# A hybrid decoder layer on eight cores: four PSUM banks in turn for the feed-forward, two for the ring, and a re-cut plan

**Profiler page.** One profiled execution on the slowest core, in us unless ns is written; L12 is line 12 of the kernel. 1 busy time (PEld: TensorE's weight loads), 2 busy tenths in 40 slices (PEclk: granted clock), 3 DMA queues, 4 the chain that ended last, 5 costly groups with the idle time before them and its releaser, 6 DMA issues.

```text
span 1889.8 us, 25974 instructions; the slowest of 8 cores (1878.7 to 1889.8 us)
## 1 busy us (share of the span) xinstructions
PE 1575.2 (83%) x7128; PEld 657.9 (35%) x7128; DVE 1137.3 (60%) x1786; ACT 932.7 (49%) x1736; POOL 543.4 (29%) x698
## 2 busy tenths in 40 slices
PE   3699788898899786876998899878977988678798
PEld 1244333343333333322343334323323333213343
DVE  1432578557766666686768666886656777432331
ACT  1211344554566655546677674456476777632110
POOL 3313424333322334423223332322223210003211
PEclk9899999989999898888999999898998999859899
DMA  6899657793769646446876577355783565708397
GB/s 150 132 140 174 133 89 110 137 187 68 123 120 155 103 83 132 76 82 119 165 126 111 99 140 140 60 91 105 143 162 60 95 110 97 162 9 136 61 152 155
DMA packets 63354, 221.69 MB, mean 117 GB/s; under 512 B 7152, under 2 KB 7408, under 8 KB 63216
## 3 DMA queue, kind: packets, MB, share of 16 engines
q0 software_dynamic: 53712, 186.34, 60.1%
q1 hardware_dynamic: 9504, 33.70, 5.3%
HBM read 389.55 MB, written 16.78 MB: 215 GB/s over the span
## 4 chain that ended last, share of the span: by engine, by line
PE 48%; DVE 20%; ACT 12%; issue 10%; DMA 5%; POOL 4%; DVEq 1%; ACTq 0%; SPq 0%; POOLq 0%
PE pp L539 10%; PE pp L523 10%; PE pp L511 10%; ACT maskb L837 4%; PE pp L680 4%; DVE sc L1094 3%; PE pp L592 2%; DVE rcp L1157 2%; PE pp L697 2%; DMA fw<-ffn_down 2%; DMA xs<-x 2%; PE pp L660 2%; DVE maskb L1124 2%; ACT R L828 2%; PE pp L670 2%
## 5 line engine op out<-in xcount | busy, mean ns | idle before, releaser
L523 PE MATMUL pp<-hT,fw 128*128 128x512 bf16 x1408 | 363.1, 397 | 75.8 <-DVE th L952 75.5
L511 PE MATMUL pp<-hT,fw 128*128 128x512 bf16 x1408 | 364.3, 398 | 30.8 <-DVE gT L959 15.6
L539 PE MATMUL pp<-gT,fw 128*128 128x512 bf16 x1408 | 336.4, 391 | 17.8 <-DVE gT L959 10.1
L828 ACT ACTIVATE R<-pp,wabs 128x512 f32<-128x512 f32 (+3 forms) x320 | 186.9, 620 | 180.4 <-DVE sc L1094 81.6
L1094 DVE SCALAR_TENSOR_TENSOR sc<-R,wsgn,sc 128x512 f32<-128x512 f32 (+3 forms) x280 | 217.3, 776 | 73.2 <-ACT R L828 54.7
L837 ACT ACTIVATE maskb<-sc,sm 128x384 bf16<-128x384 f32 (+13 forms) x154 | 201.0, 1305 | 45.9 <-DVE sm L1130 44.0
L1210 POOL DMA_DIRECT2D fw<-ffn_up x176 | 98.0, 557 | 434.2 <-PE pp L523 392.3
L523 PEld LDWEIGHTS pp<-hT,fw 128*128 128x128 bf16 x1408 | 135.0, 101 | 252.0 <-issue 120.7
L749 ACT ACTIVATE th<-pp 128x512 f32<-128x512 f32 x176 | 104.4, 594 | 239.2 <-PE pp L511 238.7
L952 DVE SCALAR_TENSOR_TENSOR th<-th,pp 128x512 f32<-128x512 f32 x176 | 120.4, 684 | 148.5 <-ACT th L749 147.9
L511 PEld LDWEIGHTS pp<-hT,fw 128*128 128x128 bf16 x1408 | 136.3, 101 | 208.8 <-issue 73.1
(11 more groups left out here) (166 smaller groups left out, 2002.0 us busy)
## 6 DMA issues: line engine op xcount, KB each, us to landing
fw<-ffn_up POOLq DMA_DIRECT2D x176, 512.0 KB, 6.6
fw<-ffn_down POOLq DMA_DIRECT2D x88, 512.0 KB, 7.0
mw<-mix_w POOLq DMA_DIRECT2D x64, 384.0 KB, 6.3
mw<-mix_w POOLq DMA_DIRECT2D x40, 512.0 KB, 7.2
xs<-x SPq DMA_DIRECT2D x32, 512.0 KB, 9.4
x<-xs SPq DMA_DIRECT2D x16, 512.0 KB, 8.8
out<-xs SPq DMA_DIRECT2D x16, 512.0 KB, 5.5
mw<-mix_w POOLq DMA_DIRECT2D x4, 400.0 KB, 6.3
```

Source lines behind the costliest of these rows:

```text
L511: mm = e.matmul(bank(b), lhsT=wv[:, c, :], rhs=hT[:, c, :], start=c == 0, stop=c == 7)
L523: mm = e.matmul(bank(b), lhsT=wv[:, c, :], rhs=hT[:, c, :], start=c == 0, stop=c == 7)
L539: mm = e.matmul(bank(b), lhsT=fslot[i % FW_SLOTS][:, q % 16 * 128:q % 16 * 128 + 128], rhs=gT[:, f, :], start=f == 0, stop=f == 21)
L828: e.activation(out=Rr[hp][:, 0:n], in_=bank(b, n), func=AF.Relu, scale=wabs[:, t, 2 * j + hp:2 * j + hp + 1]).then_inc(a_s, 1)
```

**Old kernel.**

- times of three runs: 1888.57, 1959.51, 2009.38 us
- profiled execution: 1891.32 us, span of its slowest core 1889.8 us
- spans of the eight cores: 1878.7 to 1889.8 us
- mean granted TensorE clock: 0.925 to 0.929 of full speed
- VectorE, ScalarE, GpSimd busy: 1137.3, 932.7, 543.4 us
- chain that ended last, by engine: PE 48%, DVE 20%, ACT 12%, issue 10%, DMA 5%, POOL 4%

**Task.**

```python
def swiglu(h, w1, w3, w2):
    return (jax.nn.silu(h @ w1) * (h @ w3)) @ w2
# SEQ 2048, D_MODEL 1024, D_FF 2816, 8 heads of 64, one shared key/value head, top 256 keys
x = x + 0.5 * swiglu(rms_norm(x, ffn1_norm[l]), ffn1_w1[l], ffn1_w3[l], ffn1_w2[l])
z = rms_norm(x, mix_norm[l]) @ w_in[l]     # q, k, v, qi, ki, wi, u, g_attn, g_pool
y_attn = dsa_attention(q, k, v, qi, ki, wi, topk)
    # score[t,s] = sum_h wi[t,h] * relu(qi[t,h] . ki[s]), causal; the 256 largest keys are kept,
    # softmax attention over them
y_pool = multiscale_pool(u, pool_w[l], pool_b[l], pool_scale[l])
merged = (jax.nn.sigmoid(g_attn) * (y_attn @ proj_attn[l])
          + jax.nn.sigmoid(g_pool) * (y_pool @ proj_pool[l]))
x = x + merged @ w_out[l]
x = x + 0.5 * swiglu(rms_norm(x, ffn2_norm[l]), ffn2_w1[l], ffn2_w3[l], ffn2_w2[l])
```

**Modification.** The feed-forward takes banks 0 to 3 in turn; the ring has banks 4 and 5, and also 6 and 7 while no tile is attending. The up-projection's activation becomes Silu (one VectorE operation fewer per step) where the plan has had ScalarE away from the exponential for 6 us, else Tanh as before. The plan adds 0.3 us to most steps that end on another engine than TensorE, other needs and durations, and splits long VectorE steps (the normalized activations, the sine tables, the keys, the bracket, the end of a tile) into pieces. A third buffer R is added. The sums of squares of the first block move from GpSimd to VectorE, the second weight load waits for the second piece of x, and the load of x's second chunk comes later.

```diff
-RING = (3, 4, 5)
+RING = (4, 5)
+F_BANKS = 4
...
+    SLACK = 0.3
...
                     if f == 0:
-                        need += [("ft", fb, half)]
-                    if half == 0 and n:
-                        need += [("u3", n - 1, 0)]
-                    parts = [("pe", 4 * MM)] + ([("act", 0.6), ("dve", 0.72)] if half else [])
+                        need += [("ft", fb, j) for j in range(4 * half, 4 * half + 4)]
+                    if half == 0 and n >= 2:
+                        need += [("u1", n - 2, 1)]
+                    parts = [("pe", 4 * MM)] + ([("silu", 0.6)] if half else [])
...
-                yield need, ("fs", fb, j), [("act", 0.62)] + ([("pool", 1.3)] if j else []), None
+                yield need, ("fs", fb, j), [("act", 0.62)] + ([("pool", 1.35) if fb else ("dve", 0.72)] if j else []), None
...
-        yield [("u3", 4, 1)], ("tab",), [("dve", 16.0), ("act", 3.0)], None
-        yield [], ("xl", 1), [], None
+        for i in range(21):
+            yield [("u3", 3 + i // 2, 1)], ("tab", i), [("dve", 0.8)], None
+        yield [], ("tab", 21), [("act", 3.8)], None
+        yield [("u3", 15, 1)], ("xl", 1), [], None
...
+                ring = banks[0][1] + (() if attending else (6, 7))
...
+        if what[0] == "qk":
+            attending.add(next(t for t in range(NT) if what[1] < keys_before(t + 1)))
+            if table != "exp":
+                free["act"] += 1.3
+            table, since = "exp", now
+        if parts and parts[-1][0] == "silu":
+
+            if table == "exp" and now - since > 6.0:
+                table = "silu"
+                free["act"] += 1.3
+            silu[what[1]] = table == "silu"
+            parts = parts[:-1] + [("act", 0.6)] + ([] if table == "silu" else [("dve", 0.72)])
...
+        if parts and parts[-1][0] != "pe" and what[0] not in ("cn", "br"):
+            when += SLACK
+            for z in b:
+                bank_free[z] += SLACK
...
-                    b = (52 * fb + 2 * f) % 3
+                    b = (52 * fb + 2 * f) % F_BANKS
...
-                        busy[b] = (v_u, n + 1)
+                        busy[b] = (a_th, n + 1) if SILU[n] else (v_u, n + 1 - sum(SILU[m] for m in range(n)))
...
-                        if no >= 1:
-                            e.wait_ge(v_s, 2 * no - 1 + hp)
-                        e.activation(out=Rr[hp][:, 0:n], in_=bank(b, n), func=AF.Relu, scale=wabs[:, t, 2 * j + hp:2 * j + hp + 1]).then_inc(a_s, 1)
+                        r = 2 * no + hp
+                        if r >= 3:
+                            e.wait_ge(v_s, r - 2)
+                        e.activation(out=Rr[r % 3][:, 0:n], in_=bank(b, n), func=AF.Relu, scale=wabs[:, t, 2 * j + hp:2 * j + hp + 1]).then_inc(a_s, 1)
...
+                    if SILU[n]:
+                        e.wait_ge(a_th, n + 1)
+                        e.scalar_tensor_tensor(out=gT[:, n % 22, :], in0=th[n % 2], scalar=2.0, in1=u3, op0=ALU.mult, op1=ALU.mult).then_inc(v_g, 1)
...
+                    if i == 1:
+                        e.wait_ge(d_x[1], 16)
```

More of the change, by code:

```diff
@@ L69, in make_plan @@
     free = {"pe": 0.0, "act": 0.0, "dve": 0.0, "pool": 0.0}
-    bank_free = {b: 0.0 for b in RING}
+    bank_free = {b: 0.0 for b in RING + (6, 7)}
+    attending = set()
     order = []
     MM = 0.22
+    SLACK = 0.3
     def load_fw(i):
@@ L100, in ffn @@
                     parts = [("pe", 4 * MM)] + ([("dve", 0.72)] if half else [])
-                    yield [], ("u3", n, half), parts, None
+                    yield ([("u3", n - 2, 1)] if n >= 2 and half == 0 else []), ("u3", n, half), parts, None
                 i = 33 * fb + f + FW_SLOTS
@@ L142, in mix_in @@
             yield [("mr", c)], ("mb", c), [("pe", 1.5), ("act", 0.62)], ((1, RING), 1)
-            for half in range(2):
+            for j in range(8):
                 need = [("mb", c)] + ([("wo", c - 2, 7)] if c >= 2 else [])
-                yield need, ("mt", c, half), [("dve", 2.9)], None
+                yield need, ("mt", c, j), [("dve", 0.73)], None
             if c in (0, 2):
@@ L209, in search @@
             span = (t + 1) * 128
-            yield [("tile", t)], ("br", t), [("dve", span * 0.0021 + 1.4 if t >= 2 else 0.2)], None
+            yield [("tile", t)], ("br", t, 0), [("dve", span * 0.00105 + 0.5 if t >= 2 else 0.2)], None
+            if t >= 2:
+                yield [], ("br", t, 1), [("dve", span * 0.00105 + 1.0)], None
             turned = [("mx", t - 1, len(mask_units(t - 1)) - 1)] if t else []
@@ L269, in make_plan @@
     done["xl", 0] = 12.0
+    table, since = "silu", 0.0
+    silu = {}
     makers = [scores, mix_q, search, mix_in, ffn_norm, merge, attend_qk, attend_pv, mask_turn, mix_pool, ffn]
@@ L286, in make_plan @@
             need, what, parts, banks = th[1]
+            done["o banks",] = max(bank_free[6], bank_free[7])
             if any(k not in done for k in need):
@@ L291, in make_plan @@
             if banks:
-                b = tuple(sorted(sorted(banks[0][1], key=lambda z: max(bank_free[z], held.get(z, 0.0)))[:banks[0][0]]))
+                ring = banks[0][1] + (() if attending else (6, 7))
+                b = tuple(sorted(sorted(ring, key=lambda z: max(bank_free[z], held.get(z, 0.0)))[:banks[0][0]]))
                 at = max([at] + [max(bank_free[z], held.get(z, 0.0)) for z in b])
                 if ready <= now + 0.5:
-                    mine = sorted(banks[0][1], key=lambda z: bank_free[z])[:banks[0][0]]
+                    mine = sorted(ring, key=lambda z: bank_free[z])[:banks[0][0]]
                     for z in mine:
@@ L321, in make_plan @@
         th[1] = next(th[0], None)
-    return order, free, done
-PLAN, PLAN_END, PLAN_DONE = make_plan()
+    return order, free, done, silu
+PLAN, PLAN_END, PLAN_DONE, SILU = make_plan()
 def build_nc():
@@ L370, in build_nc @@
         Eb = keep("E", 2048, BF16)
-        Rr = [keep("R%d" % i, 512, F32) for i in range(2)]
+        Rr = [keep("R%d" % i, 512, F32) for i in range(3)]
         scr = keep("scr", 3072, F32)
@@ L668, in tensor @@
                         take(6)
+                        take(7)
                     for hp in range(2):
-                        mm = e.matmul(bank(6 + hp), lhsT=vaug[:, jj, hp * 64:hp * 64 + 128], rhs=E[no % 2][:, hp * 512:hp * 512 + 512], start=jj == 0, stop=jj == t)
+                        mm = e.matmul(bank(6 + hp), lhsT=vaug[:, 2 * jj + 1 - hp:2 * jj + 3 - hp, :].rearrange("p b d -> p (b d)"), rhs=E[no % 2][:, hp * 512:hp * 512 + 512], start=jj == 0, stop=jj == t)
                     mm.then_inc(p_pv, 1)
-                    busy[6] = (v_ya, t + 1)
+                    busy[6] = busy[7] = (v_ya, t + 1)
                 elif kind in ("ga", "gp"):
@@ L717, in scalar @@
                 kind = step[0]
-                if kind == "tab":
+                if kind == "tab" and step[1] == 21:
                     e.wait_ge(v_tab, 1)
@@ L748, in scalar @@
                         e.wait_ge(v_g, n - 1)
-                    e.activation(out=th[n % 2], in_=bank(b), func=AF.Tanh, scale=0.5).then_inc(a_th, 1)
+                    if SILU[n]:
+                        e.activation(out=th[n % 2], in_=bank(b), func=AF.Silu).then_inc(a_th, 1)
+                    else:
+                        e.activation(out=th[n % 2], in_=bank(b), func=AF.Tanh, scale=0.5).then_inc(a_th, 1)
                 elif kind == "ms":
@@ L856, in scalar @@
                     e.activation(out=E[no % 2][:, 512:1024], in_=bank(b1), func=AF.Exp, scale=0.125).then_inc(a_e, 1)
-                elif kind == "fin":
+                elif kind == "fin" and step[2:] == (0,):
                     t = step[1]
@@ L884, in vector @@
             e.tensor_copy(out=ident, in_=identf).then_inc(v_id, 1)
-            bracket = {}
+            marks = {}
             for step in PLAN:
                 kind = step[0]
[L888 to L894, removed]
-                    scr_i = scb[:, 2048:2560].bitcast(I32).rearrange("p (t i) -> p t i", t=NT)
[L896 to L900, removed]
+                if kind == "tab" and step[1] < 21:
+                    i = step[1]
+                    ang, scr_f, scr_c = (scb[:, 512 * m:512 * m + 512].rearrange("p (t i) -> p t i", t=NT) for m in (1, 2, 3))
+                    scr_i = scb[:, 2048:2560].bitcast(I32).rearrange("p (t i) -> p t i", t=NT)
+                    if i == 0:
+                        e.wait_ge(d_pos, 16)
+                        e.tensor_copy(out=posf, in_=posi).then_inc(v_c, 1)
@@ new lines, in vector @@
+                    if i == 20:
+                        op.then_inc(v_tab, 1)
+                    else:
+                        op.then_inc(v_c, 1)
+                        c += 1
+                elif kind == "fs" and step[1] == 0 and step[2]:
+                    j = step[2]
+                    e.wait_ge(a_fsq, j + 1)
+                    if j >= 2:
+                        e.wait_ge(v_fa, j - 1)
```

(85 more changed lines are left out.)

201 lines of the change are left out of this document (96 added, 105 removed).

**Predicted.** TensorE was taken to bound the kernel, busy 1575.2 us, 83% of the span, with about 315 us idle. From the profiled 1891 us, -76 - 5 + 12 = -69 gave 1822 us, range 1765 to 1885.

**After the run.** The edit cost 4.3% of the run time.

The change made the kernel slower: 1967.86 us in the median against 1888 us before, a ratio of 1.0427 with a 95% interval of 1.0402 to 1.0452. The profiled execution took 1970.76 us, with a span of 1969.2 us on its slowest core.

The account below looks back on a forecast made before the run.

Parts of the forecast that it names:

- The first step: Feed-forward on four banks: TensorE's idle time is what counts; three quarters of 101.2 us of waits go, -76 us.
- the term for the ring: While a tile attends, scores, keys and small products share two banks where they had three: +12 us net.
- The front: Before the first sums, 23.3 us, mostly loading x: loading it earlier and adding on VectorE gives some -5 us.
- SiLU's table loads: In the feed-forward's activation: the loads fall on ScalarE, which is half idle; no time was added for them.
- The way to the other side: Two banks make 160 score units and 136 key steps wait for ScalarE, some 178 us, two thirds reaching TensorE: 1930 us; slower 0.10.

**Why the prediction was wrong.**

The prediction was 1822 us (1765 to 1885), a gain; the kernel took 1968 us, 4.3% more than before. The main cause is that the ring, the PSUM banks that serve everything but the feed-forward, was cut from three to two. With the bank split alone put back (three banks for the feed-forward, three for the ring) and all else of the change kept, the kernel took 1896 us, 1.0018 times the kernel before. With nothing but the ring cut to two in the kernel before, six cores took 2035 to 2049 us where the slowest had taken some 1891.

The feed-forward runs in eight blocks; the seventh needs the gated merge of the third chunk, which needs the attention of that chunk's four tiles.

- The first step was that TensorE's idle time is worth what is taken out of it, and that three quarters of 101.2 us of the feed-forward's waits, 76 us, would go. The waits did go, and the size was right: they are 32.2 us in the changed kernel, 69 us less (18.6 us of new waits for weights not counted). What failed was to take them off the time. The feed-forward is what fills TensorE while the attention goes its slow way. In the changed kernel its sixth block ended at 1271 us instead of 1379, but the third chunk's merge ended at 1539 us instead of 1431, so the seventh block began 96 us later. A stretch of 87 us without feed-forward work became one of 291 us, and the saving stood in it. The early end wasn't the saved waits' doing either: with the same order of work on three banks for each, where these waits were 77.3 us, the sixth block ended at 1276 us.
- The other step that failed, and the one that turned a gain into a loss, was the term for the ring, +12 us. It priced two banks by the waits behind the relu in the kernel before (21.9 and 15.6 us), as if the order of work stayed. Even as waits it was too small: behind the relu alone TensorE waited 92.2 us instead of 52.1. But above all the order is made anew at build time for the banks there are, and with two the attention of the third chunk's third tile finished at 1326 us instead of 1137. The changed kernel's own order run on three ring banks still took 1949 us, and an order made for three banks, run on two, took 2056 us: two banks cost either way. By the code, scores and keys want a pair of banks, and with two in all such a pair shuts out every other step; that this is what delays the attention in the plan is argued, not shown.
- The plan could have been asked. make_plan returns the time at which its simulation ends, and computed from the kernels' code that is 1744 us for the changed kernel with the bank split put back and 1854 us for the changed kernel (1681 us for the kernel before, whose plan has other durations and no slack). With a ring of two and the feed-forward on three, the function gives 1862 us, so in the plan it is the ring of two and not the fourth feed-forward bank that costs. These are simulated times, and no run on the chip tried that last split.
- The slack wasn't priced at all. This is the 0.3 us that the plan adds to most steps that end on another engine. With it set to 0 the changed kernel took 1925 us instead of 1968; beside a ring of three it costs only 0.6% (1896 against 1883 us). It lengthens how long the plan thinks a bank is held, so it bites most where banks are short. That last sentence is argued from the code; the two pairs of times show only that the costs differ.
- Part of the loss is the clock. TensorE did the same 7128 matmuls in 24.6 us more; between 1300 and 1500 us the granted clock was 0.62 and 0.67 of full speed, where the kernel before had 0.94 and 0.90. The score matmuls of 64x512 in that part took 558 ns in the mean against 407 ns. In steps of 10 us, TensorE was busy for 8.4 us from 1260 to 1270 us at full clock, for 4.0 us from 1270 to 1280 us at 0.81, and from 1330 to 1370 us the clock stood at 0.50, the lower of its two levels (1.2 of 2.4 GHz). It fell after TensorE had begun to idle, so it is a result of the hole, not its cause, though it then makes the hole longer.
- The front, the first 120 us, came out nearly as forecast and small: the wait before the first sums went from 23.3 to 20.1 us where 5 us were expected to go, and the 15.5 us behind the sine tables are gone.
- That ScalarE had room for SiLU's table loads holds: its busy time rose from 932.7 to 976.5 us, while VectorE's fell from 1137.3 to 1059.8 us. Neither bounds the kernel, so neither shows much: all that remains of the change with banks and slack put back is 0.4% (1883 us against 1892).
- The way to the other side named the right resource, two banks that make scores and keys wait for ScalarE, with 1930 us and a chance of 0.10 for slower. Its mechanism was waits of some 120 us as the order runs; the waits behind relu and exponential grew by 72 us (40.1 + 32.2), and the late attention wasn't in it. It deserved far more than 0.10: with three banks there were already 37.5 us of waits for the ring.

The lines view of the score matmuls of that shape in the two gaps, between the end of the third chunk's attention and its merge (1275 to 1431 us and 1365 to 1539 us): the kernel before, then the changed one (the second of each pair of matmuls; busy us, mean ns, idle before):

```profile
L639 PE MATMUL pp<-kiT,qiT 64*128 64x512 bf16 x21 | 8.6, 407 | 0.0
```

```profile
L676 PE MATMUL pp<-kiT,qiT 64*128 64x512 bf16 x28 | 15.6, 558 | 0.0
```

What stays open: how much the fourth feed-forward bank and the lent banks bring by themselves on the chip (the bank split put back changes the ring and the feed-forward together), and whether another ranking of the work could keep the seventh block fed with a ring of two.

**What to carry to other kernels.**

Before pricing a wait that a change removes, ask what the engine does with the time: filler that runs earlier saves nothing if its supply then runs dry, so look for the next point where it needs the slow chain. When a scarce buffer is moved from one user to another, price what the chain of work that loses it does with one fewer, not only its present waits, and above all where the order of work is computed from the buffer count; a planner's own simulated end is a first answer. One run with the buffers alone put back, and one with the order kept and the buffers changed, tell waits from order.

**What the runs showed of the hardware.**

The alternation of SiLU and exponential cost what the table load itself lasts. The lines view of the changed kernel:

```profile
L897 ACT ACT_TABLE_LOAD x17 | 21.8, 1283 | 3.9 <-PE pp L698 3.7
L788 ACT ACT_TABLE_LOAD x17 | 21.8, 1283 | 21.7 <-PE pp L548 19.1 <-DVE gT L1008 2.3
```

There are 34 of them at 1283 ns, 43.6 us of ScalarE (and one more at the start), where the kernel before, with tanh beside the exponential, had two loads in all, at 7 and at 243.5 us; after that tanh and the exponential needed no load between them, and SiLU did. The Trainium skill, "ScalarE: Activation LUTs", section What ACT_TABLE_LOAD costs, gives about 1283 ns for the load, and this trace agrees; it adds about 1380 ns for a drain, which this trace doesn't show: at 279.85 us a load of 1.28 us is followed by its ACTIVATE at 281.15 us, with no drain between them, and the relu before it had ended at 279.83 us.
